# Latent attention's heads in pairs, with the rotated score parts as two half-array products, and three changes of order

**Profiler page.** The page is one execution under the profiler, slowest core; times in us unless marked ns, Lnnn a source line. Parts: engine busy times, 40 slices in busy tenths (PEclk is TensorE's granted clock), DMA queues, the critical chain, the costliest instruction groups (busy, mean ns, idle before and its releaser), DMA issues.

```text
span 932.0 us, 12484 instructions
## 1 busy us (share of the span) xinstructions
PE 917.6 (98%) x4952; PEld 581.4 (62%) x4952; DVE 718.0 (77%) x1201; ACT 244.6 (26%) x484; POOL 40.6 (4%) x65
## 2 busy tenths in 40 slices
PE   7999999999999999999999999999999999989998
PEld 5954555855655459999744459547864444569444
DVE  3874965679899677958899854888999898564676
ACT  4414412233333222332200011311212222534110
POOL 0400000000005300000000001000000000000000
PEclk9999999999999999999999999999999999999999
DMA  9753441553509524335554437532424443411721
GB/s 332 227 184 120 173 135 46 181 167 105 201 6 263 188 92 179 136 139 181 181 181 180 178 107 236 178 115 91 181 91 181 180 151 131 153 64 47 270 91 45
DMA packets 49017, 141.78 MB, mean 152 GB/s; under 512 B 4448, under 2 KB 8448, under 8 KB 48704
## 3 DMA queue, kind: packets, MB, share of 16 engines
q1 hardware_dynamic: 46080, 134.55, 41.1%
q0 software_dynamic: 2272, 5.84, 2.6%
q10 hardware_dynamic: 608, 0.61, 0.2%
HBM read 138.89 MB, written 2.10 MB: 151 GB/s over the span
## 4 chain that ended last, share of the span: by engine, by line
PE 96%; DVE 2%; DMA 0%; ACT 0%; issue 0%; DVEq 0%; ACTq 0%
PE pair L2351 32%; PE pair L2266 25%; PE pair L2347 16%; PE pair L2615 6%; PE turned L2207 4%; PE score L2615 3%; PE turned L2615 1%; DVE arena L1168 1%; PE score L2708 1%; PE score L2453 1%; PE score L2452 1%; PE score L2508 1%; PE score L2775 1%; PE score L2358 0%; DVE ring L1168 0%; DMA ident<-in_c_ident 0%
## 5 line engine op out<-in xcount | busy, mean ns | idle before, releaser
L1168 DVE TENSOR_TENSOR arena<-arena 128x256 f32<-128x256 f32 (+5 forms) x348 | 194.8, 577 | 16.7 <-PE score L2615 4.1
L2266 PE MATMUL pair<-ring,hT 128*128 128x512 f32 (+2 forms) x320 | 129.5, 559 | 1.2 <-ACT hT L732 1.2
L2351 PE MATMUL pair<-ring,hT 128*128 128x512 f32 x256 | 116.1, 596 | 0.1
L2351 PE MATMUL pair<-ring,arena 128*128 128x512 f32 x256 | 114.6, 594 | 0.0
L2266 PEld LDWEIGHTS pair<-ring,hT 128*128 128x128 f32 x320 | 59.6, 190 | 61.2 <-issue 55.9
L2351 PE MATMUL pair<-arena 128*128 128x512 f32 x208 | 93.9, 593 | 0.0
L1168 DVE TENSOR_TENSOR arena<-pair,arena 128x512 f32<-128x512 f32 x66 | 46.4, 703 | 52.8 <-PE pair L2351 28.3
L2351 PEld LDWEIGHTS pair<-ring,arena 128*128 128x128 f32 x256 | 47.5, 190 | 54.3 <-issue 54.0
L2351 PEld LDWEIGHTS pair<-ring,hT 128*128 128x128 f32 x256 | 47.1, 190 | 52.2 <-issue 51.2
L1168 DVE TENSOR_TENSOR arena<-ring 128x2048 f32<-128x2048 f32 (+1 forms) x41 | 76.9, 1876 | 2.2 <-DMA ring<-in_w_ssm_out 0.9
L2266 PE MATMUL pair<-hT,ring 128*128 128x128 f32 (+1 forms) x448 | 72.6, 322 | 0.2 <-ACT hT L728 0.2
(11 more groups left out here) (269 smaller groups left out, 1042.8 us busy)
## 6 DMA issues: line engine op xcount, KB each, us to landing
ring<-in_w_in SPq DMA_DIRECT2D x33, 2048.0 KB, 8.3
ring<-in_w_up SPq DMA_DIRECT2D x8, 2048.0 KB, 8.7
ring<-in_w_down SPq DMA_DIRECT2D x8, 2048.0 KB, 7.8
ring<-in_w_o SPq DMA_DIRECT2D x4, 2048.0 KB, 8.6
ring<-in_w_mem_kv SPq DMA_DIRECT2D x2, 2048.0 KB, 7.7
ring<-in_w_glu SPq DMA_DIRECT2D x2, 2048.0 KB, 8.6
ring<-in_w_ssm_out SPq DMA_DIRECT2D x2, 2048.0 KB, 7.8
ring<-in_w_ukv SPq DMA_DIRECT2D x1, 2048.0 KB, 9.2
```

Of the source, the lines that this page charges most:

```text
L1168: return dve.tensor_tensor(o, a, b, op)
L2266: ins = pe.matmul(o_, s, m, start=a, stop=b)
L2351: ins = pe.matmul(h[bank_], rows[:, k, :], weights[:, k, :], start=not onto and k == 0, stop=k == 3, skip_group_check=True)
```

**Timings so far.**

- median of 3 runs: 931.16 us (931.09 to 933.39)
- the profiled execution's own time: 933.86 us
- its span: 932.0 us
- TensorE busy (PE): 917.6 us, 98%
- VectorE busy (DVE): 718.0 us, 77%
- ScalarE busy (ACT): 244.6 us, 26%
- chain that ended last, PE's share: 96%
- granted TensorE clock: 9 tenths or more in all 40 slices
- latent heads' loop on PE: 129.6 to 196.3 us
- t4 of RG on DVE: 154.06 to 156.35 us
- first value product of the heads, PE: 151.38 us
- RG's seventh product (the filler of h = 4), PE: 161.23 us
- memory's squares and rows on DVE: 192.27 to 200.33 us
- x's second turning, PE: 353.25 us

**Reference program.**

```python
def hybrid_layer(...):
    h = rms_norm(x, g_mix)
    proj = h @ w_in          # q_mla, c_kv, k_rope, q/k/v/a/r_gla, q_mem, gate_logits
    ...
    q_full = concatenate([q_nope, q_pe], axis=-1)               # 128 + 64 columns per head
    k_full = concatenate([k_nope, broadcast_to(k_pe, ...)], -1) # k_pe: one for all heads
    o_mla = causal_block_attention(q_full, k_full, v_mla, 192 ** -0.5)
    ...
    o_mem = einsum('bhsm,bmhd->bshd', p_m, v_m)      # attention over a memory, 4 heads
    gates = sigmoid(gate_logits + b_gate)
    y = gates[0] * o_mla + gates[1] * o_gla + gates[2] * o_mem
    x = x + y @ w_o
    h2 = rms_norm(x, g_ffn)
    return x + square(relu(h2 @ w_up)) @ w_down

def s5_branch(u, ...):       # second layer
    ...                      # a diagonal state space model; c_re, c_im are its C
    g = gelu(y)
    return g * sigmoid(g @ w_glu)
```

**Change tried.** The loop over latent heads becomes one over four pairs. On TensorE a pair's step is: the first filler, the turning of both heads of the pair before, the non-rotated scores of both heads, their rotated scores as products over 64 rows, one head in each half of the array in turn, the second filler, and both value products of the pair before. VectorE takes the scores of both heads, attends both heads of the pair before, and then does the group work of both fillers in the order it had. ScalarE copies and exponentials are put in the matching order. Of the fillers, none is added or removed.

Three changes of order come with it. In the gate stage, GU's `z` moves by one step, and the bias sum of GU's first block moves behind the loop. In the second layer, RA's `group_last` comes ahead of GLU's `group_rows`. In the preparation of the second layer, the first two turnings of C move from before `wo0`'s second half to between the halves of UP's first product.

```diff
@@ ScalarE, latent heads @@
-            for h in range(MH + 2):
-                if h == 1:
+            for two in range(MH // 2 + 1):
+                if two == 1:
                     group_copy(RG, 1)
                     group_copy(RG, 5)
-                if h == 2:
                     group_first(RG, by_tokens(r_gla)[0])
...
+                if two:
+                    for e in range(2):
+                        turned(softT[:, 512 * e:512 * e + 384], 384)
...
+                if two < MH // 2:
+                    for h in (2 * two, 2 * two + 1):
+                        exps("mla", h, ((0, 128, 0), (128, 256, 1)))
@@ VectorE, latent heads @@
-                if h < MH:
-                    p = scored()
...
+                if h % 2 == 0 and h < MH:
+                    for n in (h, h + 1):
+                        p = scored()
...
                 if h == MH + 1:
                     m_squares(1)
                     m_rows()
-                if h >= 2:
-                    attend("mla", h - 2, lambda t: om3[:, t, DV * (h - 2):DV * (h - 1)])
+                if h % 2 == 0 and h >= 2:
+                    for n in (h - 2, h - 1):
+                        attend("mla", n, lambda t: om3[:, t, DV * n:DV * (n + 1)])
@@ VectorE, gate stage @@
                 if i == 6:
                     group_t4(GU)
+                if i == 7:
                     group_z(GU)
-                    dve.wait_ge(sem("bgate0"), 32)
-                    link(tt(gt4[0], group(GU)[0][1], bgate[:, 0:512], ALU.add))
...
+            dve.wait_ge(sem("bgate0"), 32)
+            link(tt(gt4[0], h[1], bgate[:, 0:512], ALU.add))
@@ VectorE, glu @@
                 if s == 2:
+                    group_last(RA, ra4[2])
                     group_rows(GLU)
-                    group_last(RA, ra4[2])
                     group_t1(GLU)
@@ TensorE, latent heads @@
+            for pair_ in range(MH // 2 + 1):
+                latent_filler(2 * pair_)
+                if pair_:
+                    for i in (2 * pair_ - 2, 2 * pair_ - 1):
+                        pe.wait_ge(sem("mla_exp"), i + 1)
+                        s = soft[:, 512 * (i % 2):512 * (i % 2) + 384]
+                        turn(f"mla{i}", [s[:, 0:128], s[:, 128:256], s[:, 256:384]])
+                if pair_ < MH // 2:
+                    two = [unit("score") for _ in range(2)]
...
                     for t in range(TT):
                         w = P * (t + 1)
...
+                        for e, b in enumerate(two):
+                            r = slice(64 * e, 64 * e + 64)
+                            ins = pe.matmul(b[:, P * t:P * t + w], qpT[r, SEQ * pair_ + P * t:SEQ * pair_ + P * t + P],
+                                            kpeT[r, SEQ * e:SEQ * e + w], start=False, stop=True, skip_group_check=True)
...
+                latent_filler(2 * pair_ + 1)
+                if pair_:
+                    for i in (2 * pair_ - 2, 2 * pair_ - 1):
+                        is_turned(f"mla{i}")
...
@@ TensorE, preparation @@
-            for m in range(2):
-                turn_c(m)
             half_job("wo0", 1)
...
-            group_multiply(UP, 1, True)
+            group_multiply(UP, 1, True, 0, 2)
+            for m in range(2):
+                turn_c(m)
+            group_multiply(UP, 1, True, 1, 2)
```

More of the change, by code:

```diff
@@ L866, in _ @@
             mk3 = mk_tok.rearrange("p (t c) -> p t c", c=EH * EQ)
-            for h in range(MH + 2):
-                if h == 1:
+            for two in range(MH // 2 + 1):
+                if two == 1:
                     group_copy(RG, 1)
                     group_copy(RG, 5)
-                if h == 2:
                     group_first(RG, by_tokens(r_gla)[0])
-                if h == 7:
+                if two:
+                    for e in range(2):
+                        turned(softT[:, 512 * e:512 * e + 384], 384)
+                if two == 3:
                     take("mq", lambda t: mq3[:, t, :], cols=256)
[L875 to L880, removed]
-                if h < MH:
-                    exps("mla", h, ((0, 128, 0), (128, 256, 1)))
+                if two < MH // 2:
+                    for h in (2 * two, 2 * two + 1):
+                        exps("mla", h, ((0, 128, 0), (128, 256, 1)))
+            take("mk", lambda t: mk3[:, t, :], cols=256)
+            group_copy(MV, 1)
+            group_copy(MV, 5)
             act.wait_ge(sem("group_act"), act_at(RG, 3))
@@ L981, in _ @@
             turned(lane[:, 0:160], 160)
-            for k in range(2):
-                turned(c_turned[:, 512 * k:512 * k + 512], 512)
             act.wait_ge(sem("residual"), 2)
@@ L988, in _ @@
             row_norm(1, xres[:, 1, :], 0, "x", hup[:, 0:1024])
+            for k in range(2):
+                turned(c_turned[:, 512 * k:512 * k + 512], 512)
             group_copy(UP, 1)
@@ L1488, in _ @@
             for h in range(MH + 2):
-                if h < MH:
-                    p = scored()
[L1491 to L1495, removed]
+                if h % 2 == 0 and h < MH:
+                    for n in (h, h + 1):
+                        p = scored()
+                        s = soft[:, 512 * (n % 2):512 * (n % 2) + 512]
+                        c = 340 + 2 * (n % 4)
+                        link(scores(s, n, ((p[:, 0:128], s[:, 0:128], masks[:, 0, 128:256], c),), QW ** -0.5, None))
+                        taken_score(scores(s, n, ((p[:, 128:384], s[:, 128:384], masks[:, 0, :], c + 1),), QW ** -0.5, None))
+                        minus(n, "mla")
                 if h == MH + 1:
@@ L2434, in _, with latent_filler @@
             pe.wait_ge(sem("key_zero"), 2)
-            for h in range(MH + 2):
+            def latent_filler(h):
                 if h == 0:
@@ L2446, in _ @@
                     group_multiply(MV, 5)
-                if h < MH:
-                    b = unit("score")
+            for pair_ in range(MH // 2 + 1):
[8 more added lines that the diff above has]
+                    for e, b in enumerate(two):
+                        h = 2 * pair_ + e
+                        for t in range(TT):
+                            w = P * (t + 1)
+                            pe.matmul(b[:, P * t:P * t + w], qnT[:, SEQ * h + P * t:SEQ * h + P * t + P], knT[:, SEQ * h:SEQ * h + w],
+                                      start=t == 0, stop=False, skip_group_check=True)
@@ L2449, in _ @@
                     for t in range(TT):
                         w = P * (t + 1)
[L2451 to L2468, removed]
+                        for e, b in enumerate(two):
+                            r = slice(64 * e, 64 * e + 64)
+                            ins = pe.matmul(b[:, P * t:P * t + w], qpT[r, SEQ * pair_ + P * t:SEQ * pair_ + P * t + P],
+                                            kpeT[r, SEQ * e:SEQ * e + w], start=False, stop=True, skip_group_check=True)
+                            if t:
+                                ins.then_inc(sem("score_ready"), 1)
@@ new lines, in _ @@
+                latent_filler(2 * pair_ + 1)
+                if pair_:
+                    for i in (2 * pair_ - 2, 2 * pair_ - 1):
+                        is_turned(f"mla{i}")
+                        b = unit("score")
+                        s = softT[:, 512 * (i % 2):512 * (i % 2) + 384]
+                        v = lambda t: k16[:, t, i, NOPE:NOPE + DV]
+                        pe.matmul(b[:, 0:128], s[:, 0:128], v(0), start=True, stop=True)
+                        pe.matmul(b[:, 128:256], s[:, 128:256], v(0), start=True, stop=False)
+                        pe.matmul(b[:, 128:256], s[:, 256:384], v(1), start=False, stop=True).then_inc(sem("score_ready"), 1)
```

**Predicted.** TensorE was taken to bound the kernel (96% of the chain that ended last its own). From 931.2 us, -3.7 - 2.0 + 4.4 + 2.9 + 0.5 summed to 933.3; predicted 933.2 us, range 929.5 to 936.5.

**After the run.** The edit cost 1.0% of the run time.

The changed kernel takes 941.66 us (median of 4 runs, 941.24 to 943.32) against 931.5 us for the kernel before; the ratio is 1.0103, with a 95% interval of 1.0089 to 1.0118. The profiled execution took 941.24 us, with a span of 939.4 us against 932.0 us.

What follows compares the result with a forecast made beforehand.

Steps and rivals of the forecast that it cites:

- the late stage: Behind heads 6 and 7: their attends delay t3, squares, memory rows; turning and MV's sixth product about 2.9 us late.
- the three orders: Glu products, gate stage, second turning of x: waits of 2.4, 0.7 and 0.6 us all gone, -3.7 us.
- the half arrays: Rotated parts of the pairs: half-array passes save 0.4 to 0.6 us a pair, -2.0 us for four.
- The wait before RG's seventh product: TensorE waits for t4, which VectorE makes after two attends and z: a new wait of about 4.4 us.
- the 0.5 us for what follows: Gate stage: VectorE enters it later against TensorE, costing another 0.5 us.
- The strongest case for slower: Gate stage: VectorE, nine tenths busy, makes level after level wait, 936 us; slower by over 0.3% given 0.37.

**Why the prediction was wrong in size.**

Main cause: the kernel got 10.2 us slower because VectorE's program puts the attends of a pair of heads ahead of group work that TensorE needs sooner, while the pair's values now come one or two group products later. VectorE idles until the values are there and then is late with all else. With that work put ahead of the attends, and the pairs left as they are, the kernel takes 928.94 us instead of 941.66: 12.7 us, more than the whole loss. The forecast was 933.2 us, within 929.5 to 936.5, with 0.50 on no change; the time lies 5 us above the range. The direction of the sum was right. Three of its terms were mis-sized (the late stage, the three orders, the half arrays), and two costs were left out: the half clock behind the first wait, and the pairing itself.

- **The wait before RG's seventh product: forecast 4.4 us, measured 4.43 us. Right, but not all of it.** The step was that TensorE waits while VectorE attends two heads and only then makes z and t4, the sum of weight blocks that this product needs. It priced the wait and not what the wait does to TensorE, and that is the step that was left out, worth 2.4 us. The granted clock fell to 0.50, its lower level of 1.2 GHz, within the idle stretch, and the next product took 5.87 us instead of 3.43. With z and t4 ahead of the two attends the kernel took 935.25 us, 6.4 us less. With the wait filled by a needless repeated product it took 939.43 us, 2.2 us less, and the product behind it 3.54 us. The Trainium skill, in "TensorE: Matmul & The Clock Gate", Part 1, gives 1.2 GHz as the array's default state, which activity releases to 2.4 GHz. By that rule, this case's trace agrees, with 0.50 granted in the product behind 4.43 us of idle time and 1.00 when most of that time was filled.
- **The late stage: forecast 2.9 and 0.5 us, measured 6.3 us.** The step was that the attends of heads 6 and 7 hold up t3, the squares, the memory rows and t2. It was right, and so was its size: without these attends in front, MV's sixth product starts 3.1 us sooner after MV's first, where 2.9 us was forecast. The step that failed is the 0.5 us for what follows: VectorE's lag was taken to run into slack in the gate stage. It came up as two more waits of TensorE, 1.13 us for VectorE and 1.43 us for ScalarE's copy, which stood behind a sigmoid that waited for VectorE; from start to start this part lost 2.8 us more. With this work put first as well, the time fell from 935.25 to 928.94 us.
- **The three changes of order: forecast 3.7 us, measured 2.7 us** (the kernel before with these alone took 928.69 us). The step was to count three waits as gone. Glu's wait of 2.4 us is gone from the trace. The gate stage's 0.7 and the preparation's 0.6 us were counted whole, where another wait stood close behind each: 0.56 and 0.39 us. By the traces 3.66 us of waits went and 0.95 us came, 2.7 us in all. A wait's removal is worth the difference to the next one.
- **The half-array products: forecast 2.0 us, measured 1.0 us** (928.94 against 929.9 us with full arrays). The step was 0.4 to 0.6 us saved in the passes of each pair. The passes did give 0.45 us: eight of them take 0.86 us instead of 1.31. What the sum left out is what comes back: the next product takes 0.11 us longer, and a wait for ScalarE's copy is longer by 0.25 us once. The Trainium skill, in "TensorE: Matmul & The Clock Gate", Part 3, says that products in distinct row groups overlap. This case's trace agrees in kind: a factor of 1.5 where two would be perfect.
- **The pairing itself** was given no cost beside these waits. With all rows in use and both orders mended it stands at 929.9 us against 928.69 us without pairs, 1.2 us. The traces show the exponentials of two heads and not of one ahead of ScalarE's copy, for which RG's third product waits 0.2 us (0.45 with half arrays); the rest of the 1.2 us, close to the spread of the runs, isn't traced to a row and stays open.

From 931.4: -2.7 (orders), +1.2 (pairing), -1.0 (half arrays), +6.3 (late stage), +6.4 (wait and clock) makes 941.6 us. Each term is the difference of two medians in a row of kernels, so they must add up; what bears them out are the traces.

The strongest case for slower was named as VectorE not catching up in the gate stage and making level after level wait, 936 us, 2.7 above the sum. Two such waits came and cost about that, 2.8 us; the clock, another 2.4 us, was on no list. The time left the range by what follows from the two delays and wasn't priced (the half clock and the gate stage's waits, 4.9 us above the sum by the medians), by savings counted too high (2.0 us) and by the pairing's own cost (1.2 us).

**What to carry to other kernels.**

When steps of one engine are paired, look at the program of each engine that takes the results: whatever stands behind a take that now comes later is delayed with it, so put there only what nobody awaits. Price a new wait of TensorE of some us as the wait and the half clock behind it (4.43 us of wait brought 2.44 us more here; behind waits of 0.3 to 1.4 us the same trace shows the full clock), and follow the lag of a nearly full engine until an idle stretch has really absorbed it. A gain from passes that overlap is kept where they lie on the path (1.0 us here), but it is small beside one wait.

**What the runs showed of the hardware.**

Behind TensorE's wait of 4.43 us the granted clock was 0.50. It was seen at 0.50 behind a shorter wait too, but, by the executions' mean clocks, not each time. The profiled execution of the kernel before (933.86 us against a median of 931.5) has its glu wait, then a slow stretch, 16 passes in 3.30 us from start to start where the ones around take 1.9:

```profile
830.36 0.82 PE L2207 MATMUL turned<-ident,arena 128*128 128x128 f32 x6
833.57 3.46 PE L2347 MATMUL pair<-arena,ring 128*128 128x128 f32 x16 [2.39 <-ACT arena L745]
836.87 0.82 PE L2207 MATMUL turned<-ident,arena 128*128 128x128 f32 x6
```

```profile
833.00:834.00 1.00, 0.43 (x2) 0.46 (x3) 1.00 (x1) 1.00 (x3) 0.00 (x0) 0.59 0.00 0
834.00:835.00 1.00, 1.00 (x7) 1.00 (x7) 1.00 (x1) 0.19 (x1) 0.00 (x0) 0.50 0.00 0
```

Of 29 executions of the kernel before that ran beside the experiments, 19 took 930.8 to 931.7 us at a mean granted clock of 1.000, and 10 took 933.0 to 934.0 us at 0.998. None of the 7 runs with the three changes of order alone, which have no glu wait, shows 0.998. That those 10 all lost their time in glu is inferred from the one trace and isn't shown.

In one execution of the kernel with the repeated product, the granted clock was 0.66 from 214 to 219 us, behind two waits of 0.96 and 1.23 us that lie 1.1 us apart; in the one profiled execution of the change the same two waits were followed by 1.00. That stretch's first product took 5.23 us there and 3.53 here.
